# Value products of a forget-gate pair: both heads in one slot, chunks interleaved on the two column halves

## The diff under test

For a forget-gate pair, the product with the values is no longer split over two slots. Both heads are done in slot 7, and each of the three chunks of keys is issued for the first head and then for the second: the two write to different column halves of the array (partitions 0 to 63 and 64 to 127 of bank 7). Both wait for the transposed probabilities of the second head. The number and the shapes of the matmuls stay; the differential heads, which use all 128 columns, keep their order. The semaphore `pv_done` still counts one for each head.

```diff
@@ -61,7 +61,7 @@
     for _j in range(2):
         _p = DIFF_HEADS + 2 * (_g - DIFF_HEADS) + _j
         TURN_AT[BASE[_g] + 5 + _j] = _p
-        MEET_AT[BASE[_g] + 6 + _j] = _p
+    MEET_AT[BASE[_g] + 7] = DIFF_HEADS + 2 * (_g - DIFF_HEADS)
@@ -588,26 +588,24 @@
-            def meet_values(l, p):
-
-                if p < DIFF_HEADS:
-                    o, c, w, part = p, 0, P, 0
-                else:
-                    f = p - DIFF_HEADS
-                    o, c, w, part = DIFF_HEADS + f // 2, HEAD * (f % 2), HEAD, HEAD * (f % 2)
+            def meet_values(l, p0):
+
+                o = p0 if p0 < DIFF_HEADS else DIFF_HEADS + (p0 - DIFF_HEADS) // 2
+                heads = [(p0, 0, P)] if p0 < DIFF_HEADS else [(p0, 0, HEAD), (p0 + 1, HEAD, HEAD)]
                 pe.wait_ge(turn_taken, l * TURNS + (TURN_USES["vt", o] + 1))
-                if part == 0:
-                    if 1 <= o <= DIFF_HEADS:
-                        pe.wait_ge(diff_taken, l * DIFF_HEADS + o)
-                    elif o > DIFF_HEADS:
-                        pe.wait_ge(mixed, l * KD + (MIX_ORDER.index(o - 1) + 1))
-                pe.wait_ge(pt0_ready, l * HEADS + (p + 1))
-                pe.wait_ge(pt1_ready, l * HEADS + (p + 1))
-                b, i = bank[7][part:part + w, :], p % 2
-                pe.matmul(b[:, 0:LEN], v0[:, o % 2, c:c + w], pt0[:, i, :], start=True, stop=False, skip_group_check=True)
-                pe.matmul(b[:, META:LEN], v12[:, o % 2, 0, c:c + w], pt1[:, i, 0:KEYS1], start=False, stop=False, skip_group_check=True)
-                pe.matmul(b[:, META + P:LEN], v12[:, o % 2, 1, c:c + w], pt1[:, i, KEYS1:KEYS1 + P], start=False, stop=True,
-                          skip_group_check=True).then_inc(pv_done, 1)
+                if 1 <= o <= DIFF_HEADS:
+                    pe.wait_ge(diff_taken, l * DIFF_HEADS + o)
+                elif o > DIFF_HEADS:
+                    pe.wait_ge(mixed, l * KD + (MIX_ORDER.index(o - 1) + 1))
+                pe.wait_ge(pt0_ready, l * HEADS + (heads[-1][0] + 1))
+                pe.wait_ge(pt1_ready, l * HEADS + (heads[-1][0] + 1))
+                for p, c, w in heads:
+                    pe.matmul(bank[7][c:c + w, 0:LEN], v0[:, o % 2, c:c + w], pt0[:, p % 2, :], start=True, stop=False, skip_group_check=True)
+                for p, c, w in heads:
+                    pe.matmul(bank[7][c:c + w, META:LEN], v12[:, o % 2, 0, c:c + w], pt1[:, p % 2, 0:KEYS1], start=False, stop=False, skip_group_check=True)
+                for p, c, w in heads:
+                    pe.matmul(bank[7][c:c + w, META + P:LEN], v12[:, o % 2, 1, c:c + w], pt1[:, p % 2, KEYS1:KEYS1 + P], start=False, stop=True,
+                              skip_group_check=True).then_inc(pv_done, 1)
```

## The computation

```python
def fox_block(qs, qpos):
    q, c_q = qs
    mask = pos[None, :] <= qpos[:, None]
    s = (jnp.einsum('bhqd,bhkd->bhqk', q, k_f).astype(jnp.float32) * f_scale
         + c_q - cum[:, :, None, :])
    p = jax.nn.softmax(jnp.where(mask, s, -jnp.inf), axis=-1)
    return jnp.einsum('bhqk,bhkd->bhqd', p.astype(v_f.dtype), v_f)   # 8 heads, d = 64
...
o_b = sweep_query_blocks(fox_block, (q_f, cum[..., None]), pos)
mixed = jnp.concatenate([o_a * jax.nn.silu(dz), o_b * jax.nn.silu(fz)], axis=-1)
return h + jnp.einsum('bld,dp->blp', mixed, w_out)
```

## The kernel as it stood

| | |
|---|---|
| median of 3 runs | 1960.65 us (1960.14 to 1960.93) |
| the profiled execution's own time | 1961.59 us |
| its span | 1959.8 us |
| PE busy | 1826.5 us (93%) |
| DVE busy | 1437.1 us (73%) |
| ACT busy | 1187.4 us (61%) |
| PE share of the chain that ended last | 80%, DVE 12% |
| of it the two value-product lines listed, L607 and L608 | 1% each |
| mean granted TensorE clock | 0.965 |

### Profiler output for the unedited kernel

The page is one execution under the profiler, slowest core; times in us unless marked ns, Lnnn a source line. Parts: engine busy times, 40 slices in busy tenths (PEclk is TensorE's granted clock), DMA queues, the critical chain, the costliest instruction groups (busy, mean ns, idle before and its releaser), DMA issues.

```text
span 1959.8 us, 28649 instructions
## 1 busy us (share of the span) xinstructions
PE 1826.5 (93%) x10360; PEld 1564.9 (80%) x10360; DVE 1437.1 (73%) x1545; ACT 1187.4 (61%) x1312; POOL 142.0 (7%) x184
## 2 busy tenths in 40 slices
PE   5999799979699999689999999999999999999997
PEld 5887688769689998687887878878788788787885
DVE  6654555549855557956878878878788788787885
ACT  5563465446444446355777776776767767767664
POOL 0211021115100002400000000000000000000000
PEclk9999999998899999788999999999999999999998
DMA  6321332143345453235888989989899898898991
GB/s 250 130 86 67 141 131 96 56 170 116 129 146 192 139 204 115 102 129 225 344 333 345 345 323 351 348 324 345 318 360 347 319 351 339 332 349 314 350 359 68
DMA packets 67847, 464.85 MB, mean 237 GB/s; under 512 B 7989, under 2 KB 8661, under 8 KB 15797
## 3 DMA queue, kind: packets, MB, share of 16 engines
q1 hardware_dynamic: 67061, 461.15, 62.8%
q0 software_dynamic: 704, 2.63, 0.4%
HBM read 462.71 MB, written 1.05 MB: 237 GB/s over the span
## 4 chain that ended last, share of the span: by engine, by line
PE 80%; DVE 12%; ACT 4%; issue 3%; DMA 0%; POOL 0%; ACTq 0%; DVEq 0%; SPq 0%; POOLq 0%
PE bank L400 23%; PE bank L401 23%; PE bank L402 23%; DVE wlo L391 3%; ACT whi L386 2%; PE bank L882 2%; PE bank L491 2%; PE bank L890 2%; DVE cacc L1480 2%; DVE csq L1480 2%; PE bank L919 1%; DVE rstd L1276 1%; PE bank L607 1%; PE bank L608 1%; DVE msb L1450 1%
## 5 line engine op out<-in xcount | busy, mean ns | idle before, releaser
L391 DVE TENSOR_TENSOR wlo<-raw,whi 128x2048 fp32r<-128x2048 f32 (+2 forms) x454 | 1012.0, 2234 | 280.3 <-ACT whi L386 279.1
L386 ACT ACTIVATE whi<-raw 128x2048 fp32r<-128x2048 f32 (+2 forms) x454 | 843.9, 1862 | 264.4 <-PE bank L402 262.4
L400 PE MATMUL bank<-whi,hthi 128*128 128x512 f32 x896 | 366.7, 409 | 7.8 <-DVE wlo L391 7.8
L401 PE MATMUL bank<-wlo,hthi 128*128 128x512 f32 x896 | 356.0, 397 | 0.0
L402 PE MATMUL bank<-whi,htlo 128*128 128x512 f32 x896 | 355.8, 397 | 0.0
L400 PE MATMUL bank<-uhi,whi 128*128 128x272 f32 (+2 forms) x1072 | 321.4, 300 | 27.1 <-DVE ulo L1293 20.2
L402 PE MATMUL bank<-uhi,wlo 128*128 128x272 f32 (+2 forms) x1072 | 313.1, 292 | 0.0
L401 PE MATMUL bank<-ulo,whi 128*128 128x272 f32 (+2 forms) x1072 | 312.8, 292 | 0.0
L400 PEld LDWEIGHTS bank<-uhi,whi 128*128 128x128 f32 (+1 forms) x1072 | 209.3, 195 | 31.4 <-issue 22.2
L401 PEld LDWEIGHTS bank<-ulo,whi 128*128 128x128 f32 (+1 forms) x1072 | 209.5, 195 | 0.6
L402 PEld LDWEIGHTS bank<-uhi,wlo 128*128 128x128 f32 (+1 forms) x1072 | 208.9, 195 | 0.0
(11 more groups left out here) (284 smaller groups left out, 2261.3 us busy)
## 6 DMA issues: line engine op xcount, KB each, us to landing
raw<-in_wm SPq DMA_DIRECT2D x338, 1024.0 KB, 4.8
raw<-in_w SPq DMA_DIRECT2D x66, 1024.0 KB, 4.8
raw<-in_w SPq DMA_DIRECT2D x18, 768.0 KB, 4.2
raw<-in_w SPq DMA_DIRECT2D x16, 704.0 KB, 3.9
raw<-in_w SPq DMA_DIRECT2D x14, 512.0 KB, 3.5
raw<-in_w SPq DMA_DIRECT2D x2, 576.0 KB, 3.6
h_in<-in_hT SPq DMA_DIRECT2D x1, 1088.0 KB, 9.9
gmb<-in_gmb POOLq DMA_DIRECT2D x1, 1024.0 KB, 6.7
```

What stands on the lines that cost most here:

```text
L386: act.activation(whi[:, n % RING, 0:c], raw[:, n % RAW, 0:c], ACT.Copy).then_inc(hi_ready, 1)
L391: dve.tensor_tensor(wlo[:, n % RING, 0:c], raw[:, n % RAW, 0:c], whi[:, n % RING, 0:c].bitcast(F32), ALU.subtract).then_inc(lo_ready, 1)
L400: pe.matmul(out, s_hi, m_hi, start=start, stop=False, skip_group_check=shared)
L401: pe.matmul(out, s_hi, m_lo, start=False, stop=False, skip_group_check=shared)
```

## On the chip

The edit hardly moved the run time (-0.4%).

The changed kernel takes 1954.14 us as the median of six runs (1950.91 to 1955.38); the kernel before, run beside it, 1960.8 us (1960.14 to 1963.5). The ratio is 0.996, with a 95% interval from 0.9947 to 0.9973: faster by 0.3 to 0.5%. Measured once more in another set of runs it was 1953.94 us against 1961.97 us, a ratio of 0.9962 (0.9948 to 0.9976). The profiled execution took 1950.91 us, the fastest of its six, and its span is 1949.1 us, 10.7 us less than that of before. So part of the difference between the two profiles, some 4 us, is the spread of single executions and not the change; single stretches have to be compared, and spans only with care.

What follows compares the result with a forecast made beforehand. TensorE mostly runs without a gap in forget-gate slots, so savings reach the end except at waits for VectorE and GpSimd: 1.1 + 0 + 1.35 + 1.35 = 3.8 us a layer, 7.6 in two, less 0.6, giving 1953.6 us (1950.5 to 1959.5).

Steps and rivals of the forecast that it cites:

- The weakest step: Forget-gate value products: the row-half overlap of the score matmuls carries over to column halves, a pair costing about 1.45 us instead of 2.80.
- The first pair: First forget-gate pair of a layer: its saving reaches the end nearly in full, about 1.1 us; VectorE waits for that product.
- The second pair: Second forget-gate pair of a layer: its saving only lengthens TensorE's 3.03 us wait for probabilities at 169.04, counted as 0.
- almost always busy: VectorE from the first pair's product at 137.77 until 161: said to have hardly any idle time and to lag behind.
- The clock behind that wait: Behind TensorE's longer wait for probabilities at 169: a longer stay at the low clock, 0.6 us taken off the saving.
- The third and fourth pairs: Last two forget-gate pairs of a layer: each saves 1.35 us that reaches the end.
- The sum: Whole kernel: 3.8 us a layer, 7.6 us in two, less 0.6 us for the clock; 1960.65 - 7.0 = 1953.6 us.
- The way to the other side: Value products: column halves don't overlap, a pair takes 2.8 us in one slot, 1961 to 1962 us; within 0.2%: 0.25.

## Afterwards

### Why the prediction was right

The forecast was 1953.6 us, between 1950.5 and 1959.5; the kernel takes 1954.1 us, 0.4% less than the 1960.8 us of before. **The main cause: the value products of the two heads of a pair now run at the same time on the two column halves of TensorE, 1.40 us for both where each took 1.40 us alone.** With both heads put on the same half, in the same slot and order (the second then overwrites the first), a pair took 2.50 us and the kernel 1962.55 us, a ratio of 1.0008 to before.

**What a row on row halves said about column halves.** The weakest step was to carry the overlap seen in the scores, which use the two row halves, over to the column halves, at 1.45 us a pair. It held: 1.40 us, the time of one head alone. The Trainium skill, "TensorE: Matmul & The Clock Gate", section "Why this matters for your kernels", calls packing by output columns symmetric to packing by rows, with matmuls that run concurrently; this case agrees, with 2.50 us for both heads on one half against 1.40 us on two. "TensorEngine Tiling (Array Packing)" of the Trainium skill, section "Theoretical Speedup", gives up to two times for a dimension of 64 or less, and two heads one after the other, 2.79 us, over 1.40 us is that limit, 2.0.

**The order of issue, which the prediction passed over.** It took the overlap from the two halves without asking for the interleave. With the three chunks of one head issued ahead of the three of the other, on the same two halves, there was none: 2.79 us a pair, and 1957.95 us for the kernel. The Trainium skill, "TensorE: Matmul & The Clock Gate", section "The mechanism" (of packing), says that matmuls start and end strictly in program order; that fits, as a head's own chunks, all on one half, ran one after the other here, and the second head's stood behind them. It doesn't say why the first head's last chunk and the second's first, on different halves, did not overlap either; that stays open.

**The first pair: right in kind, too small in size.** The saving was put at about 1.1 us, as VectorE's work at that point was taken to hold it back. It was 1.53 us in both layers: the gated mix starts at 136.22 instead of 137.77, directly behind VectorE's copies of the values, and the rest was made good where VectorE had been idle 0.49 us ahead of the scores and was now idle 0.25 us. Taken in steps, 0.14 of the 1.53 us come with both heads in one slot, head by head (scores 14.53 us after the head sums instead of 14.67 us), 0.29 with the chunks in turn on one half (2.79 to 2.50 us) and 1.10 with the second half; without the turn the second half brought nothing.

**The second pair: nothing, as forecast.** A chain from the first pair's scores through VectorE and ScalarE sets when GpSimd has the third pair's probabilities, and TensorE waits for them. The wait grew from 3.03 to 4.06 us, and the point behind it, counted from the first pair's scores, moved by 0.00 and 0.01 us: it comes 31.37 to 31.40 us behind those scores in both layers of all eight profiles, however the second pair is done. That VectorE was "almost always busy" on the way isn't so: it was idle for 2.30 us at one place, waiting for ScalarE's part of a weight split, and for some 0.2 to 0.5 us at five others; that changed nothing, as ScalarE's part stood behind the same chain. With only this pair changed the kernel took 1963.38 us, against 1960.78 us beside it; with all but this one 1951.84 us, against 1954.14 us with all four.

**The clock behind that wait: right in kind, too small in size.** The prediction took off 0.6 us in two layers. Behind a wait of 4.1 us the work from the first transpose to the third pair's value products took 10.2 us on average of six stretches, behind one of 2.7 to 3.0 us 9.5 us on average of eight: 0.6 us a layer, 1.3 us in two. It varies from stretch to stretch (9.49 to 10.69 us and 8.03 to 10.66 us), so this size is an estimate. It is why the third pair brought 0.64 us in one layer (10.38 us of work, 9.64 us before) and 1.59 us in the other (9.49 us, 9.69 us before). In the changed kernel the granted clock fell to half its full level, 1.2 GHz, inside the wait and stayed there for some microseconds of work; with seven matmuls put into the wait whose result nobody reads it stayed at 1.00, 2.4 GHz, the work took 8.03 us, and the kernel 1951.08 us against 1953.94 us beside it. The Trainium skill, "TensorE: Matmul & The Clock Gate", section "Why this matters for your kernels", advises against idle gaps of TensorE between bursts of matmuls, as they bring back the half clock; the traces agree: behind thirteen of fourteen waits of 2.7 to 4.1 us it was at half, behind the two of 0.86 us at full level.

**The third and fourth pairs** were put at 1.35 us each. The fourth gave 1.50 and 1.49 us; the third 0.64 and 1.59 us, with the price of the clock in it.

**The sum.** Forecast 7.0 us; the medians differ by 6.7 us, and by 8.0 us in the second set of runs; the two attention stretches of the profiles by 8.3 us. The larger first pair and the larger price of the clock partly cancel, so the hit is closer than its terms. Single executions of the kernel before ranged from 1955.08 us, at a mean granted clock of 0.970, to 1964.79 us, at 0.964, in 29 runs. Differences of 2 us between medians are not explained here: with both heads in one slot, head by head, the median was 2.8 us below that of before, and its trace gains 0.8 us up to the output tiles; with both heads on one half it was 1.8 us above, and its trace is 1.4 us shorter in the attention layers.

The way to the other side was no overlap and 1961 to 1962 us; its condition didn't come about. Two kernels that have no overlap stand on both sides of it: 1962.55 us with both heads on one half, and 1957.95 us head by head on two.

### What to carry to other kernels

Two products of 64 output rows each, with operands of their own, went side by side on the column halves of the array at the price of one, 1.40 us, when they were issued in turn, chunk by chunk; with one issued whole ahead of the other, naming two halves wasn't enough (2.79 us). Before counting such a saving for every place where it is made, look behind each place for the next wait of TensorE: what lies ahead of a wait that another engine's chain sets comes back as idle time, and as idle time it can cost more than nothing, since TensorE may come out of it at half its clock. There the change can be left out (1951.84 us without it at the second pair, 1954.14 us with it, not shown to differ), or the gap filled (1951.08 us against 1953.94 us).

### What the runs showed of the hardware

- Weight loads went side by side on the column halves as well: the four 64-column loads of the first chunk (two heads) were through in 0.19 us on two halves, and were strung out over 0.64 us on one. Whether on one half the loads hold each other back or the matmuls between them do isn't told apart.
- Idle time of TensorE had a price behind it: the same work took 8.03 us at the full granted clock, 10.2 us on average behind 4.1 us of idle time, and behind 2.7 to 3.0 us once 8.03 us and otherwise 9.5 us or more. The kernel with only the second pair changed, in which nothing but this idle time was made longer by design, was 2.6 us slower than before; in its profile 2.0 of 3.2 us lie in the work behind the longer wait, the rest at the output tiles of the same layers, where the clock fell to half again and why is open.
- TensorE could be given work whose result nobody reads to keep its clock: seven such matmuls, 3.4 us of work in a wait of 4.1 us, made the kernel 2.9 us faster.
